# Weight heads kept at byte 128 and rests at byte 0 of every 256, and the last norm's parts placed one half of a block later

**Trace summary.** The page is one execution under the profiler, slowest core; times in us unless marked ns, Lnnn a source line. Parts: engine busy times, 40 slices in busy tenths (PEclk is TensorE's granted clock), DMA queues, the critical chain, the costliest instruction groups (busy, mean ns, idle before and its releaser), DMA issues.

```text
span 2353.6 us, 42745 instructions
## 1 busy us (share of the span) xinstructions
PE 2314.9 (98%) x18613; PEld 2080.8 (88%) x18613; DVE 1372.0 (58%) x1986; ACT 1064.9 (45%) x1648; POOL 160.5 (7%) x199
## 2 busy tenths in 40 slices
PE   7999999999999999999999999999999999999998
PEld 7999999988887788998998998998997999989986
DVE  5478675665566455445545455455455556657676
ACT  5445444443443345444453453443444444445452
POOL 0010212211221000000010010010000000000000
PEclk9999999999999999999999999999999999999999
DMA  6545444524443476445665555555565555565653
GB/s 240 185 147 186 139 148 158 175 91 136 128 128 131 146 269 217 160 144 171 224 196 190 191 195 197 194 190 192 195 197 179 188 187 190 179 206 175 189 174 125
DMA packets 233399, 414.78 MB, mean 176 GB/s; under 512 B 28449, under 2 KB 49588, under 8 KB 232052
## 3 DMA queue, kind: packets, MB, share of 16 engines
q1 hardware_dynamic: 213900, 385.39, 50.6%
q10 hardware_dynamic: 19312, 26.65, 3.3%
HBM read 401.43 MB, written 18.44 MB: 178 GB/s over the span
## 4 chain that ended last, share of the span: by engine, by line
PE 93%; DVE 3%; ACT 2%; DMA 1%; issue 1%; POOL 0%; SPq 0%; ACTq 0%; DVEq 0%; POOLq 0%
PE bank L743 46%; PE bank L746 33%; PE bank L1587 1%; ACT weights_head L695 1%; PE bank L1597 1%; DVE weights_rest L702 1%; PE bank L1594 1%; PE bank L2023 1%; PE bank L2039 1%; PE bank L1914 1%; PE bank L2031 1%; PE bank L1930 1%; PE bank L1298 1%; PE bank L1292 1%; PE bank L1570 1%
## 5 line engine op out<-in xcount | busy, mean ns | idle before, releaser
L702 DVE TENSOR_TENSOR weights_rest<-weights_raw,weights_head 128x1024 fp32r<-128x1024 f32 (+1 forms) x696 | 847.5, 1224 | 675.2 <-ACT weights_head L695 674.1
L695 ACT ACTIVATE weights_head<-weights_raw 128x1024 fp32r<-128x1024 f32 (+1 forms) x696 | 735.5, 1058 | 998.2 <-PE bank L743 524.1
L743 PE MATMUL bank<-operand_head,weights_head 128*128 128x256 f32 x1968 | 576.0, 293 | 4.8 <-DVE weights_rest L702 2.7
L743 PE MATMUL bank<-operand_rest,weights_head 128*128 128x256 f32 x1968 | 547.9, 278 | 0.0
L743 PE MATMUL bank<-operand_head,weights_rest 128*128 128x256 f32 x1968 | 546.9, 278 | 0.0
L743 PEld LDWEIGHTS bank<-operand_head,weights_head 128*128 128x128 f32 x1968 | 370.4, 188 | 26.6 <-issue 10.6
L743 PEld LDWEIGHTS bank<-operand_rest,weights_head 128*128 128x128 f32 x1968 | 370.9, 188 | 0.5
L743 PEld LDWEIGHTS bank<-operand_head,weights_rest 128*128 128x128 f32 x1968 | 370.4, 188 | 0.0
L743 PE MATMUL bank<-second_operand_head,weights_head 128*128 128x256 f32 x1280 | 355.7, 278 | 0.3 <-DVE second_operand_rest L939 0.2
L743 PE MATMUL bank<-second_operand_rest,weights_head 128*128 128x256 f32 x1280 | 354.2, 277 | 0.0
L743 PE MATMUL bank<-second_operand_head,weights_rest 128*128 128x256 f32 x1280 | 353.9, 277 | 0.0
(11 more groups left out here) (393 smaller groups left out, 2352.9 us busy)
## 6 DMA issues: line engine op xcount, KB each, us to landing
weights_raw<-in_w_in_dram SPq DMA_DIRECT2D x120, 1024.0 KB, 5.2
weights_raw<-in_mlp_w_up_dram SPq DMA_DIRECT2D x64, 1024.0 KB, 5.2
weights_raw<-in_mlp_w_down_dram SPq DMA_DIRECT2D x64, 1024.0 KB, 5.0
weights_raw<-in_w_out_dram SPq DMA_DIRECT2D x32, 1024.0 KB, 5.1
weights_raw<-in_xattn_wk_dram SPq DMA_DIRECT2D x16, 1024.0 KB, 6.1
weights_raw<-in_xattn_wv_dram SPq DMA_DIRECT2D x16, 1024.0 KB, 5.5
weights_raw<-in_xattn_wq_dram SPq DMA_DIRECT2D x16, 1024.0 KB, 5.0
weights_raw<-in_xattn_wo_dram SPq DMA_DIRECT2D x16, 1024.0 KB, 5.0
```

The lines of the kernel that those rows point to most:

```text
L695: self.act.activation(head, raw, ACT.Copy).then_inc(self.head_made, 1)
L702: self.dve.tensor_tensor(rest, raw, head.bitcast(F32), ALU.subtract).then_inc(self.rest_made, 1)
L743: m = pe.matmul(bank[:, o:o + T], w[:, k, c * P:(c + 1) * P], x[:, kt, :], **kw)
```

**Old kernel.**

- median of 3 runs: 2357.11 us
- the profiled execution, its own time: 2354.88 us
- its span in the trace: 2353.6 us
- TensorE (PE) busy: 2314.9 us, 98%
- VectorE (DVE) busy: 1372.0 us, 58%
- ScalarE (ACT) busy: 1064.9 us, 45%
- share of the chain that ended last: PE / DVE / ACT: 93% / 3% / 2%
- L702, the rests (DVE), 696 times: mean 1224 ns
- L695, the heads (ACT), 696 times: mean 1058 ns
- DMA engines, mean rate: 176 GB/s

**Task.**

```python
h = h + mixed @ w_out                                     # after the two mixers, whose inputs are xn @ w_in
h = h + cross_attention(rmsnorm(h), rmsnorm(mem), ...)    # wq, wk, wv, wo: 2048 x 2048 each
hn = rmsnorm(h, norm_mlp)
h = h + square(relu(hn @ mlp_w_up)) @ mlp_w_down          # 2048 x 8192, 8192 x 2048
x = rmsnorm(h, norm_final)                                # the "last norm" of the change, u = 4
x = x @ w_in_2 ...                                        # the second block: attention, @ w_out_2, layer norm
```

**Change tried.** The tiles of raw weights and rests, which lay 128 or 0 bytes past a multiple of 256 in turn by their slot, all lie at 0; the heads, which also took turns, all lie at 128. Blocks that stream their weights choose a place inside the tile (0 or 64) and keep it, so only the places in `flip` blocks change. The activations that stream there lie at 64, as before. In the last norm (u = 4) the transposes of parts 0 to 2 stand ahead of half 3 and not 2 on TensorE, the heads ahead of half 4 and not 3 on ScalarE, the rests ahead of half 5 and not 4 on VectorE. The squares and the product with the gain stay ahead of half 1.

```diff
--- before.py
+++ after.py
@@ -394,19 +394,19 @@
 
 
         at = room.at
-        turns = lambda n: [P * (1 - k % 2) for k in range(n)]
-        raw = [take(f"weights_raw{j}", P, SLOT_K * COLS + 48, past=past) for j, past in enumerate(turns(SLOTS))]
+        raw = [take(f"weights_raw{j}", P, SLOT_K * COLS + 48, past=0) for j in range(SLOTS)]
         room.at = at
-        rest = [take(f"weights_rest{j}", P, SLOT_K * COLS + 48, dt=F32R, past=past) for j, past in enumerate(turns(SLOTS))]
-        head = [take(f"weights_head{k}", P, HALF_K * COLS + 48, dt=F32R, past=past) for k, past in enumerate(turns(RING))]
+        rest = [take(f"weights_rest{j}", P, SLOT_K * COLS + 48, dt=F32R, past=0) for j in range(SLOTS)]
+        head = [take(f"weights_head{k}", P, HALF_K * COLS + 48, dt=F32R, past=P) for k in range(RING)]
         both = [take("operand_" + x, P, KT * T + 16, dt=F32R, past=0) for x in ("head", "rest")]
 
-        def places(tiles, to):
-
-            steps = [0 if to is None else (to - past) % 256 // 4 for past in turns(len(tiles))]
-            return [x[:, n:n + x.shape[1] - 48].rearrange("p (k n) -> p k n", n=COLS) for x, n in zip(tiles, steps)]
-
-        self.raw, self.rest, self.head = ({to: places(tiles, to) for to in (None, 0, 64)} for tiles in (raw, rest, head))
+        def places(tiles, past, to):
+
+            on = 0 if to is None else (to - past) % 256 // 4
+            return [x[:, on:on + x.shape[1] - 48].rearrange("p (k n) -> p k n", n=COLS) for x in tiles]
+
+        self.raw, self.rest, self.head = ({to: places(tiles, past, to) for to in (None, 0, 64)}
+                                          for tiles, past in ((raw, 0), (rest, 0), (head, P)))
         self.operand, self.moved = ([x[:, n:n + KT * T].rearrange("p (k t) -> p k t", k=KT) for x in both] for n in (0, 16))
         self.cst = take("constants", P, N_CONST)
         self.par, self.mix_gain = take("parameters", P, 2 * P), take("norm_mix_columns", P, KT)
@@ -2300,7 +2300,8 @@
                 pe.wait_ge(*self.par_in.at("mix"))
             self.tensor_turn(pair)
         walk(ORDER["mixers"]["tensor"], b=self.tensor_stream(), g=self.tensor_heads(), r=self.tensor_pairs())
-        follow = lambda u, c: {2: lambda: self.tensor_follow(u, c)} if c >= 0 else {}
+
+        follow = lambda u, c: {3 if u == 4 else 2: lambda: self.tensor_follow(u, c)} if c >= 0 else {}
         for c in range(4):
             run(along(self.tensor_block(B_OUT + c, {2 * k: (self.split_dve, k + 1) for k in range(4)}), follow(2, c - 1)))
         run(along(self.tensor_block(B_Q, self.follow_needs(2)), follow(2, 3)))
@@ -2511,7 +2512,7 @@
         def follow(u, c):
             if c < 0:
                 return {}
-            return {1: lambda: self.scalar_follow_squares(u, c), 3: lambda: self.scalar_follow_heads(u, c)}
+            return {1: lambda: self.scalar_follow_squares(u, c), 4 if u == 4 else 3: lambda: self.scalar_follow_heads(u, c)}
 
         for c in range(4):
             run(along(self.scalar_block(B_OUT + c), {**follow(2, c - 1), **({0: (load_k, load_v)[c - 1]} if c in (1, 2) else {})}))
@@ -2580,7 +2581,7 @@
                     self.vector_follow_sum(u)
                 self.vector_follow_rests(u, c)
 
-            return {4: rests, **({1: lambda: self.vector_follow_gain(c)} if u == 4 else {})}
+            return {5 if u == 4 else 4: rests, **({1: lambda: self.vector_follow_gain(c)} if u == 4 else {})}
 
         for c in range(4):
             arrived = (lambda g: (self.h_in.sem, 16)) if c == 0 else None
```

**Predicted.** The prediction took TensorE to bound the kernel: 2357.1 us, less 2.9 us for the last norm's waits, plus 0 us for the tiles' places, gave 2354.2 us, with a range of 2350.0 to 2358.0 us.

**After the run.** The kernel needs nearly the same time, 0.35% less.

| | before | after |
|---|---|---|
| median of 6 runs each | 2355.55 us (2354.97 to 2358.02) | 2347.37 us (2346.91 to 2349.02) |
| ratio, 95% interval | | 0.9965 (0.9955 to 0.9976) |
| the profiled execution, its own time | 2354.88 us | 2347.51 us |
| its span | 2353.6 us | 2345.9 us |
| TensorE / VectorE / ScalarE busy | 2314.9 / 1372.0 / 1064.9 us | 2308.6 / 1371.4 / 1064.6 us |

(With its new runs the kernel before has a median 1.6 us lower than the 2357.11 us that I started from.)

The account below looks back on a forecast made before the run.

Parts of the forecast that it names:

- TensorE bounds the kernel, and only its step or its waits count: Whole kernel: TensorE busy 98% of the span, 93% of the last-ending chain; only a shorter step or removed wait pays.
- With 2.72 us of matmuls put ahead of the transposes, three waits of 0.96 us disappear, 2.9 us: Last norm: half a block of matmuls ahead of the transposes removes TensorE's three idle times, -2.9 us.
- The norm's heads and rests one half later could make the refill late: Strongest way to a slower end: weight refills half late in three blocks, 8.2 us wait less 2.9 saved, 2362.4 us.
- The places are worth nothing, since a slow pairing would show as an uneven step between halves: Tile places of heads and rests: pace stays even across slots through all four pairings of 128 and 0, so 0 us.
- the rows that I used: Profile rows cited for even pace: mlp_w_up, 768 matmuls in 87.32 us, 113.7 ns each; w_in, 180 in 20.70 us.
- The mean of 115.0 ns that I took from the w_in stage: The w_in stage: 180 matmuls in 20.70 us, 115.0 ns each, cited for places being worth nearly nothing.

**Why the prediction was right in one part and wrong in the other.**

The main cause of the 8.2 us is two separate gains of about 4 us each. The last norm's parts one half later, alone, gave 4.1 us; the places of heads and rests, alone, gave 3.9 us. I had forecast 2354.2 us, and the kernel takes 2347.37 us. Of these 6.8 us, 3.9 are the places, which I had put at nothing, 1.2 are the norm's parts, which I had put at 2.9, and 1.6 are the kernel before itself, whose median of 6 runs is that much under the 2357.11 us that I started from.

- "TensorE bounds the kernel, and only its step or its waits count": this held. VectorE's and ScalarE's busy times moved by 0.6 and 0.3 us.
- "With 2.72 us of matmuls put ahead of the transposes, three waits of 0.96 us disappear, 2.9 us": the mechanism was right, all three are gone from the trace. The size was short: a wait costs more than the idle time, as the overlap with the matmul in front is lost (0.16 us) and the first transpose's step is 165 and not 108 ns. That makes 1.18 us for each, 3.5 us in the trace, and 4.1 us between the medians (interval 1.9 to 6.1).
- "The norm's heads and rests one half later could make the refill late": it did not happen. The matmuls run on behind the transposes without a gap.
- "The places are worth nothing, since a slow pairing would show as an uneven step between halves": this is the step that failed. I took the pace as a property of the half that is running, and looked at stretches far from any disturbance, where it is even. The slow pace has a memory. When weights stand still and activations stream, TensorE steps at 113.3 ns or at about 118 ns. A disturbance (a wait, other matmuls between, the step from streamed to stationary weights) can leave it in the slow pace. In a half with the head at byte 128 and the rest at byte 0 past a multiple of 256 it gets back within 4 to 9 matmuls where an mlp_w_up stage starts. With the activations at byte 64, a half of one of the other three pairings keeps the slow pace that it is entered in, and then has about 100 to 133 ns more than 24 steps of 113.3 ns. This holds for spells that have settled: some end elsewhere within 18 matmuls of the disturbance, but in the eight traces none that lasted longer ended in another pairing unless something came between. No uninterrupted stretch went from the fast pace to the slow one: in the kernel before, half 4 of the stage's first block runs at 113.3 ns with the very places with which half 0 runs at 118 ns. By slot in turn, the good pairing came in halves 2 and 6 of each block, so each slow spell lasted up to four halves; with the fixed places every half is a good one, and what is left are spells cut short and started again by the next disturbance. Summed over the weight products, the time above these even steps fell by 3.7 us in the trace of the whole change, and by 4.0 us with the places alone.
- The sign was in the rows that I used: 768 matmuls in 87.32 us are 113.70 ns each, where the even steps I had looked at were 113.33. 0.37 x 768 = 0.28 us a stage were not in the pace that I called even. The mean of 115.0 ns that I took from the w_in stage was no such sign: the steps inside that piece are 113.3 ns, and its length holds a slow first step and the last matmul's full length.

The proof of the memory is what takes the good pairing away. With heads and rests all at 0 the mlp_w_up stage took 90.45 us (87.1 + 32 x 0.10 = 90.3 had been expected), the kernel 22.8 us more than before; with all at 128 the stage took 90.46 us and the kernel 9.5 us more. With only the rests fixed at 0 the gain was 2.5 us, with only the heads fixed at 128 it was 3.2 us: each alone makes the good pairing come more often.

The pairing is not the whole of it. With everything at 128 the kernel lost only 9.5 us and not the 22.8 us of everything at 0, though the mlp_w_up stages are as slow: the other matmuls and waits that come between leave the fast pace behind more often there.

What stays open is what inside TensorE or its memory reads makes the two paces. In the slow one the records show matmuls of 281 ns with everything at 128 and of 279 to 280 ns with everything at 0, and not 276; weight loads of 192 ns among those of 188 stand beside the first and not beside the second. The edits also move the tiles laid out behind the weights, by whole multiples of 256 bytes. No run moves those alone; that the pace follows the pairing from half to half within one kernel speaks against them as the cause. The Trainium skill, in "SBUF — State Buffer", section "Who interferes with whom", gives TensorE two independent read ports, one for the streamed operand and one for weight loads, and "TensorE: Matmul & The Clock Gate", section "Step-by-step: what each phase is for", says that loading the next weights does not steal read bandwidth from the running matmul. From that one would conclude that places within 256 bytes do not matter. That the two operands' reads collide is not shown here, but that the place of the stationary operand sets how long the slow pace lasts is, at about 107 ns in 24 matmuls, so the measurement goes ahead of that conclusion. The Trainium skill, in "Trainium Kernel Development and Optimization", section "Performance Expectations", calls matmul busy time a bad metric for how close a kernel is to its limit, because matmuls are pipelined. This case agrees: the busy share was 98% in kernels of 2347 and of 2378 us. That of the weight loads, which the same passage recommends, hardly told them apart either, at 88% and 89%.

**What to carry to other kernels.**

Where a matmul-bound stage repeats thousands of equal steps, divide its length by its count to a tenth of a nanosecond and compare with the shortest step: a difference of 0.3% can be a slow spell at each start, not a uniform cost. Do not judge the place of operands by a stretch in the middle of a long quiet run; look at the 50 steps behind each disturbance, and test a suspected pairing by making it the only one. A part that waits on another engine's chain costs TensorE more than the idle time that the profile lists (here 1.18 us for 0.96 us), so move it by one unit of work if that covers the chain.

**What the runs showed of the hardware that was not expected.**

The pace with a memory, as above: one and the same stage of 768 matmuls took 87.09, 87.28, 87.32 or 90.45 us with nothing changed in its work but the operands' places within 256 bytes.

The granted clock was not full throughout. In every profile it was 0.50 in the last 9 to 12 us, and in some it also fell once near the start; the page's slices of 59 us are too coarse to show either. The kernel before, in three stretches around the early fall and in two around the late one (stretch, its length, TensorE busy, granted clock, DMA share, GB/s):

```profile
40.00:45.10 5.10, 2.60 (x23) 1.00 0.87 300
45.14:48.54 3.40, 3.40 (x19) 0.50 0.11 42
48.60:55.00 6.40, 6.36 (x54) 1.00 0.39 121
...
2320.00:2342.00 22.00, 18.02 (x78) 1.00 0.01 2
2342.31:2353.60 11.29, 4.48 (x18) 0.50 0.51 186
```

After the change, the first three of these stretches:

```profile
40.00:45.10 5.10, 2.63 (x23) 1.00 0.86 296
45.14:48.54 3.40, 3.40 (x32) 1.00 0.25 93
48.60:55.00 6.40, 5.81 (x51) 1.00 0.50 164
```

At 0.50 (1.2 GHz) a step took 213 ns, and the 3.4 us of the early fall cost 1.7 us. Ahead of it TensorE had been busy for 2.60 of 5.10 us, and in the kernel after for 2.63 us with no fall. Five of the eight profiled executions had such an early fall (before, the norm alone, the heads alone at 128, all at 0, all at 128), three did not (after, the places alone, the rests alone at 0). Over the 33 runs of the kernel before the mean granted clock was 0.998 in 2, 0.997 in 25 and 0.996 in 6; over the 11 with the places alone it was 0.998 in 5. So the early fall may have become rarer, which could be part of the 3.9 us of the places, but no run isolates that. It is likely a small part: among the executions with a mean clock of 0.997 alone, the median of before is 2354.99 us (25 of them) and that of the places alone 2351.52 us (6), still 3.5 us apart.
